# A two-layer decoder step on one core: the work between the layers shared out anew, and one output tile added earlier

## The chip, the core and the metric

The kernel runs on one core of a Trainium2 chip. The metric is the device time of one execution in microseconds; the time given for a kernel is the median of its runs. TensorE (PE) does the matrix products and the transposes, VectorE (DVE) and ScalarE (ACT) evict, split and combine, GpSimd (POOL) splits weights and updates states, SyncE (SP) and ScalarE issue the DMAs. The engines run side by side and wait for each other on semaphores.

## The reference

One inference step of a decoder trunk with two layers, for 1024 prompt tokens and 8 sample tokens (together 1032 columns) of width 1024:

```python
for l in range(DEPTH):
    h = rmsnorm(x, norm_mix[l])
    if l % 2 == 0:
        out = even_mixer(h, ...)        # pooling and short convolution
    else:
        out = mamba2_mixer(h, ...)      # convolution of width 4, chunked scan, gated group norm
    x = x + out
    x = x + mem_xattn(rmsnorm(x, norm_xa[l]), mem_k[l], mem_v[l], w_xa_q[l], w_xa_o[l])
y = rmsnorm(x, norm_final)
```

The change lies mostly in the passage from the attention of layer 0 to the mixer of layer 1: the sum `x`, its RMS norm, and the projection `h @ w_in` of the mixer, of which some columns are the step sizes `dt`, some the tensors B and C of four groups, some the scan's input `x` and some its gate `z`. The tensors x, B and C go through a causal convolution of width 4 whose last three inputs of the sample tokens come from `state_ssm_conv`. The scan's four groups are done one after the other, and each ends with an output product that is added to the residual.

## The kernel before, in words

Activations lie with channels on the partitions: `x` is 8 tiles of 128 channels by 1032 columns, worked in three pieces of 344. For precision each product is made of three passes: every operand is split into a rounded high part and the low rest (`w_hi`, `w_lo`, `h_hi`, `h_lo`), and high x high, high x low and low x high are summed in PSUM. A projection of one 128-column weight tile (`project`) is 8 steps of 9 products; its sum lies in one of two PSUM sets of three banks, `acc[0]` or `acc[1]`. Two more banks, `M0` and `M1`, take small things.

Weights go through two slots: SyncE loads `w_raw` when the slot's earlier split is done, a splitter makes `w_hi` and `w_lo`, TensorE takes the slot (`take`, line 773) and, with its first product on the new slot, marks the other as free (`w_used`). A `Tally` counts the slots and results alike on all engines, so that each engine knows by counting which semaphore value to wait for. In the first stage (keys and values of the memory) ScalarE makes the high parts and VectorE the low ones; after it GpSimd makes both (`split`, lines 664 and 667). The order on each engine is the order of the program text. The passage, engine by engine:

- **TensorE.** The last two output units of the attention (`out_unit`, product line 1090) give eight output tiles, alternately in `acc[0]` and `acc[1]`. `raw_pair` (product line 908) then makes two projections at once: the tile with the step sizes and the B tile of group 0. It does so from `x` with the gain but without the norm's scale, and the scale is multiplied into the results. The two share the steps: first step of one, first step of the other when its weight is split, then in turns. Between the steps lie the token sums of the squares (18 one-column products, line 873) and, later, the spreading of the reciprocal roots over the partitions (18 products, line 895). The C tile of group 0 follows (`project_part`, line 800), from the normed halves, in its midst the turning of the step-size rows (line 1331). After it TensorE waits for `dta` (step sizes times A), makes their running sums (line 1337), turns the stored convolution states (24 transposes, line 1342), turns the sums back (line 1346), makes the chunk totals (line 1348) and spreads sample values with 8x8 products (line 1355). Then group 0 begins: one projection (x tile 0), the turning of the sample columns of B and C (line 1411, behind the semaphore `s_conved`), four projections, and the scan's chunks.
- **ScalarE.** It makes the high parts and squares of each `x` tile, then the root (Sqrt) of the token sums and the copies of the spread scale `nscale`; then the normed high parts; then the chain of the step sizes (`dte`, `dtl`, `acs_r`, `acs_e`, `dab`, `cdec`, `toe`), and only behind it the convolution's end for B (SiLU), the eviction, first tap and SiLU for C, and SiLU of their sample columns (`sample_finish`, line 1859), which sets `s_conved`.
- **VectorE.** `raw_norm` adds the output tiles to `x` (`add_tile`, line 2169), sums the squares (line 2177), makes low parts (line 2194) and the reciprocals (line 2101), then `h`, `h_lo` from `nscale` (lines 2441 and 2436) with the two evictions of the pair (lines 2448 and 2452). `taps_of` adds the three other taps of a convolution (line 2464), `sample_taps` those of the sample columns (lines 2477 to 2483).
- **GpSimd.** `split(3)` makes the first three weights of layer 1 between the layers; the splits of the scan's groups follow.

At the end of the first three scan groups TensorE makes eight output tiles of four steps (`out_project`, product line 829), the first into `acc[1]`, then in turns. VectorE there first does the taps of the next group's C tile and its sample taps, and only then adds the eight tiles (`add_chunk((1, 0))`).

In the memory stage TensorE takes 32 weight tiles (`memory_tile`, product line 991), and between them turns other rows: those of `x` with tiles 1 to 8, the parameters with 9, the sample `x` with 10, the pool states with 11 and the conv states with 12.

## Time and profile before

| | |
|---|---|
| median of 3 runs | 2368.7 us (2368.44 to 2371.11) |
| time of the profiled execution | 2366.18 us |
| its span, first to last instruction | 2364.3 us |
| mean granted TensorE clock | 0.987 |
| TensorE busy, products | 2254.5 us (95%) |
| VectorE busy | 1269.1 us (54%) |
| GpSimd busy | 861.6 us (36%) |
| ScalarE busy | 697.5 us (30%) |

The span is that of the one profiled execution; its own device time is 1.9 us more. A granted clock of 1 is 2.4 GHz, 0.5 is 1.2 GHz. Products overlap in TensorE, so that the duration of one is longer than its distance to the next: the distance of two start times is the better price. In a timeline, a line with xN merges N instructions, and the bracket at its end gives the idle time of the engine before it and what ended that.

### The profile page before, as it was taken

Reading aid. Unit: us, or ns where it says so; the run is one execution under the profiler, and the core shown is the slowest. Engines: PE = TensorE matmul, PEld = TensorE weight load, DVE = VectorE, ACT = ScalarE, POOL = GpSimd, SP = SyncE. Lnnn points to the kernel's source line nnn. Section 1 sums busy time; section 2 is a strip of 40 time slices with the busy share of each in tenths; the row PEclk is TensorE's granted clock in tenths of the full one; section 3 lists DMA queues with packets and bytes.
Section 4 is the critical chain, followed back from the end, with each engine's and each line's share of the span. In section 5 each row is a group of like instructions: output and inputs, shape, how many; then the busy total and the mean of one; then the engine's idle time right before and its main releaser. Section 6 shows DMA issues by size and latency. Waiting matters only on the chain. (4 is left out here: it accounts for less than half of the span.)

```text
span 2364.3 us, 35243 instructions
## 1 busy us (share of the span) xinstructions
PE 2254.5 (95%) x14671; PEld 2165.2 (92%) x14671; DVE 1269.1 (54%) x2019; ACT 697.5 (30%) x1218; POOL 861.6 (36%) x442
## 2 busy tenths in 40 slices
PE   8999999999999999999889989999999999999997
PEld 7889999999999999998779889988988998899987
DVE  5654545323333338445764872676377367774456
ACT  5421110000000014223436442245234324342235
POOL 0014444344433434332323533443354344343321
PEclk9999999999999999999989999999999999999999
DMA  7641111111111113343203421332232224133332
GB/s 237 202 131 45 41 49 44 45 45 44 45 53 44 44 47 116 125 134 115 70 21 85 130 76 45 86 102 77 58 106 73 72 54 130 48 125 117 134 125 90
DMA packets 256639, 202.98 MB, mean 86 GB/s; under 512 B 7459, under 2 KB 239603, under 8 KB 255445
## 3 DMA queue, kind: packets, MB, share of 16 engines
q1 hardware_dynamic: 206302, 128.81, 18.7%
q10 hardware_dynamic: 50207, 72.35, 9.3%
q8 instruction: 92, 1.51, 0.3%
q14 instruction: 38, 0.31, 0.0%
HBM read 180.68 MB, written 21.14 MB: 85 GB/s over the span
## 5 line engine op out<-in xcount | busy, mean ns | idle before, releaser
L664 POOL TENSOR_TENSOR w_hi<-w_raw,zero 128x1024 fp32r<-128x1024 f32 x150 | 294.1, 1961 | 1163.4 <-PE acc L800 764.8
L800 PE MATMUL acc<-h_hi,w_hi 128*128 128x344 f32 x2472 | 553.4, 332 | 12.2 <-DVE q_lo L2316 4.3
L800 PE MATMUL acc<-h_lo,w_hi 128*128 128x344 f32 x2472 | 526.6, 321 | 0.0
L800 PE MATMUL acc<-h_hi,w_lo 128*128 128x344 f32 x2472 | 524.0, 320 | 0.0
L800 PEld LDWEIGHTS acc<-h_hi,w_hi 128*128 128x128 f32 x2472 | 414.2, 190 | 35.4 <-issue 24.5
L800 PEld LDWEIGHTS acc<-h_lo,w_hi 128*128 128x128 f32 x2472 | 419.6, 190 | 0.0
L800 PEld LDWEIGHTS acc<-h_hi,w_lo 128*128 128x128 f32 x2472 | 414.5, 189 | 0.0
L667 POOL TENSOR_TENSOR w_lo<-w_raw,w_hi 128x1024 fp32r<-128x1024 f32 x150 | 400.9, 2673 | 11.7
L2169 DVE TENSOR_TENSOR x<-acc,x 128x1032 f32<-128x1032 f32 x144 | 177.1, 1232 | 290.2 <-PE acc L829 227.9
L2464 DVE SCALAR_TENSOR_TENSOR xb<-raw,prm,xb 128x1024 f32<-128x1024 f32 x48 | 91.5, 1907 | 112.8 <-ACT xb L1848 111.7
L1875 ACT ACTIVATE dec<-dec,acs_p 128x128 f32<-128x128 f32 x256 | 78.1, 388 | 52.8 <-DMA dec<-acs_rows 52.4
L991 PE MATMUL acc<-m_hi,w_hi 128*128 128x256 f32 x256 | 75.7, 296 | 12.2 <-DVE w_lo L2114 11.0
L1727 ACT ACTIVATE prob<-M,mx,nrstd 128x256 f32<-128x256 f32 x64 | 36.2, 565 | 173.4 <-DVE mx L2346 141.1
L829 PE MATMUL acc<-y_hi,w_hi 128*128 128x344 f32 x384 | 81.3, 320 | 0.4 <-DVE y_lo L2302 0.4
L829 PE MATMUL acc<-y_hi,w_lo 128*128 128x344 f32 x384 | 81.6, 321 | 0.0
L829 PE MATMUL acc<-y_lo,w_hi 128*128 128x344 f32 x384 | 81.4, 320 | 0.0
L2114 DVE TENSOR_TENSOR w_lo<-w_raw,w_hi 128x1024 fp32r<-128x1024 f32 x35 | 43.0, 1228 | 68.6 <-ACT w_hi L1492 68.2
L2278 DVE TENSOR_TENSOR cv<-acc,c_sb 128x1032 f32<-128x1032 f32 x8 | 9.9, 1233 | 129.8 <-PE acc L800 129.8
L829 PE MATMUL acc<-o_hi,w_hi 128*128 128x344 f32 x288 | 63.4, 329 | 11.9 <-DVE x L2169 9.3
L991 PE MATMUL acc<-m_lo,w_hi 128*128 128x256 f32 x256 | 72.7, 284 | 0.0
L991 PE MATMUL acc<-m_hi,w_lo 128*128 128x256 f32 x256 | 72.7, 284 | 0.0
L1492 ACT ACTIVATE y_hi<-cy 128x1032 fp32r<-128x1032 f32 x8 | 8.5, 1068 | 199.2 <-DVE cy L2300 199.2
(379 smaller groups left out, 3975.0 us busy)
## 6 DMA issues: line engine op xcount, KB each, us to landing
w_raw<-in_w_in_even SPq DMA_DIRECT2D x48, 512.0 KB, 3.9
w_raw<-in_w_in_odd SPq DMA_DIRECT2D x41, 512.0 KB, 3.9
cache<-in_cache_mem_k ACTq DMA_DIRECT2D x16, 1024.0 KB, 7.7
cache<-in_cache_mem_v ACTq DMA_DIRECT2D x16, 1024.0 KB, 5.2
dec<-acs_rows ACTq DMA_DIRECT2D x32, 512.0 KB, 4.8
w_raw<-in_w_xa_k SPq DMA_DIRECT2D x16, 512.0 KB, 5.4
w_raw<-in_w_xa_v SPq DMA_DIRECT2D x16, 512.0 KB, 4.2
w_raw<-in_w_out_even SPq DMA_DIRECT2D x16, 512.0 KB, 3.7
```

Source lines behind the costliest of these rows:

```text
L664: pool.tensor_tensor(hi, raw_ap, zcol.to_broadcast([P, width]), ALU.add).then_inc(w_hi_done, 1)
L667: pool.tensor_tensor(lo, raw_ap, hi.bitcast(F32), ALU.subtract).then_inc(done, 1)
L800: ins = pe.matmul(acc[a][:, n * 512:n * 512 + CH], wt[:, s, w], mv[:, k, n * CH:(n + 1) * CH], start=(k == 0 and j == 0), stop=(k == KT - ...
L829: ins = pe.matmul(acc[a][:, n * 512:n * 512 + CH], wt[:, s, at:at + P], mv[:, k, n * CH:(n + 1) * CH], start=(k == 0 and q == 0), stop=(k ...
L991: ins = pe.matmul(acc[s][:, 1024:1024 + NM], wt[:, s, w], mv[:, k, :], start=(k == 0 and j == 0), stop=(k == KT - 1 and j == 2))
L1492: return act.activation(out, in_, ACT.Copy).then_inc(done, 1)
L1727: act.activation(prob[:, i % 2, :], MS[i % 2][:, 0:NM], ACT.Exp, bias=mx[:, i:i + 1], scale=nrstd[:, i:i + 1], accum_out=rsum[:, i:i + 1]) ...
L1875: ins = act.activation(dec[m % 3][:, e, :], dec[m % 3][:, e, :], ACT.Relu, scale=-1.0, bias=acs_p[:, c, h:h + 1])
L2114: dve.tensor_tensor(w_lo[:, u % 2, :], w_raw[:, u % 2, :], w_hi[:, u % 2, :].bitcast(F32), ALU.subtract)\
L2169: dve.tensor_tensor(t3(x[:, m, :]), a3(a), t3(x[:, m, :]), ALU.add).then_inc(moved[a], 1)
L2278: dve.tensor_tensor(t3(cv[:, i, 2:2 + T]), a3(a), t3(c_sb[:, :]), ALU.mult).then_inc(moved[a], 1)
L2464: ins = dve.scalar_tensor_tensor(out=dst[:, 0:TP], in0=raw[:, k:k + TP], scalar=sw[:, k, src:src + 1], in1=dst[:, 0:TP], op0=ALU.mult, op1 ...
```

## The change

Five things are done, all at once.

1. The first three weights of layer 1 are no longer split by GpSimd. ScalarE copies the high part (`scan_hi`), VectorE subtracts (`scan_lo`), each at a fixed place in its order: the first behind ScalarE's fourth tile and VectorE's fifth add, the second behind the eighth, the third behind the step-size rows. In `raw_pair` each of the two projections now begins with two steps.
2. The norm between the layers: in place of token sums, root, reciprocal and spread, TensorE multiplies a 128x128 matrix of ones with the sum of squares, which gives each token's sum on every partition; ScalarE takes Ln and then Exp with the factor -0.5.
3. The first projection of group 0 is made ahead of the wait for `dta`, and not at the start of group 0.
4. The convolution states are loaded in the memory stage, by three DMAs into a cleared buffer `sc3`, turned there by eight transposes with memory tile 13 and copied to `st_sc`; the 24 transposes and the copy in layer 1 go. Some buffers are placed elsewhere.
5. At the end of the first three scan groups VectorE adds the first output tile ahead of the C tile's taps, and the other seven behind the sample taps as so far.

The core of the diff (semaphore counts that only shift are left out):

```diff
@@ gpsimd
+            pool.memset(sc3[:, :], 0.0).then_inc(zeroed, 1)
...
-            split(3)
+            scan_units.extend(t.unit() for _ in range(3))
@@ tensor, raw_pair
-                part(0, s0, marks0, (0,))
+                part(0, s0, marks0, (0, 1))
                 s1, marks1 = take()
                 begin(1)
-                part(1, s1, [], (0,))
-                for k in range(1, KT - 3):
+                part(1, s1, [], (0, 1))
+                pe.wait_ge(sq_added, 14)
+                for i in range(2):
+                    pe.matmul(MS[i][:, :], one.to_broadcast([P, P]), nsum[:, i * 512:i * 512 + 512], start=True, stop=True)\
+                      .then_inc(scale_spread, 1)
+                for k in range(2, KT - 3):
                     part(0, s0, [], (k,))
                     part(1, s1, [], (k,))
-                    if k == 1:
-                        pe.wait_ge(sq_added, 14)
-                        token_sums(nsum, M0)
                     if k == 2:
-                        spread_rows(scales_at(3), 0)
+                        pe.wait_ge(scale_moved, 1)
+                        pe.matmul(M0[:, 0:NB], one.to_broadcast([P, P]), nsum[:, TP:T], start=True, stop=True).then_inc(scale_spread, 1)
@@ tensor, memory stage
-                pe.wait_ge(st_rows_in, 32)
+                pe.wait_ge(st_rows_in, 16 * 5)
...
+                elif u == 13:
+                    rows_in(12)
+                    for k in range(KT):
+                        ins = pe.transpose(acc[0][:, k * P:k * P + 88], sc3[0:88, k * P:(k + 1) * P], ident[0:88, 0:88])
+                    ins.then_inc(rows_turned, 1)
@@ tensor, before the scan
             project_part(0, s, marks, range(4, KT), 3 * KT)
+            project(1)
 
             pe.wait_ge(dt_made, 2)
...
-            begin(1)
-            pe.wait_ge(sc_loaded, 16)
-            for i in range(24):
-                ins = pe.transpose(acc[1][:, 32 * i:32 * i + 24], sc_rows[0:24, i * P:(i + 1) * P], ident[0:24, 0:24])
-            ins.then_inc(result, 1)
@@ tensor, ssm_group
-                project(1)
+                if g:
+                    project(1)
                 pe.wait_ge(s_conved, 2 * g + 1)
@@ scalar, memory stage, at u == 3
+                    for i in range(3):
+                        act.dma_start(sc3[32 * i:32 * i + 24, :],
+                                      ins["state_ssm_conv"][0].rearrange("b t c -> (b t) c")[:, i * D:(i + 1) * D]).then_inc(st_rows_in, 16)
@@ scalar, between the layers
-            act.dma_start(sc_rows[0:24, :], ins["state_ssm_conv"][0].rearrange("b t c -> (b t) c")).then_inc(sc_loaded, 16)
...
+            def scan_hi(i):
+                s, n = scan_units[i]
+                act.wait_ge(w_loaded[s], 16 * n)
+                act.wait_ge(w_used[s], n)
+                copy(w_hi[:, s, :], w_raw[:, s, :], mw_hi_done)
...
                 if j == KT - 1:
+                    scan_hi(1)
                     square()
...
+                if j == 3:
+                    scan_hi(0)
-            root(M0, scales_at(3), D)
-            scale_rows(nscale, 0)
+            for i in range(2):
+                act.wait_ge(scale_spread, i + 1)
+                act.activation(nscale[:, i * 512:i * 512 + 512], MS[i][:, :], ACT.Ln, bias=eps, scale=1.0 / D).then_inc(scale_moved, 1)
+            act.wait_ge(scale_spread, 3)
+            act.activation(nscale[:, TP:T], M0[:, 0:NB], ACT.Ln, bias=eps, scale=1.0 / D).then_inc(scale_moved, 1)
+            act.wait_ge(scale_moved, 3)
+            act.activation(nscale[:, :], nscale[:, :], ACT.Exp, scale=-0.5).then_inc(scale_moved, 1)
...
             for j in range(KT):
+                if j == 4:
+                    scan_hi(2)
                 act.wait_ge(h32_ready, KT + j + 1)
@@ vector, memory stage, at u == 13
+                    dve.wait_ge(rows_turned, 13)
+                    dve.tensor_copy(st_sc.rearrange("p (i k) r -> p k i r", i=3),
...
@@ vector, raw_norm
+                def scan_lo(i):
+                    s, _ = scan_units[i]
+                    dve.wait_ge(mw_hi_done, 35 + i + 1)
+                    dve.tensor_tensor(w_lo[:, s, :], w_raw[:, s, :], w_hi[:, s, :].bitcast(F32), ALU.subtract).then_inc(w_split[s], 1)
+
                 for m in range(KT):
                     add_tile(m, m % 2)
                     if m >= 2:
                         add_square(n_th, m - 1, nsum, nsq)
-                    if m in (3, 5, 7):
+                    if m in (3, 5):
                         low(m // 2 - 1)
+                    if m == 4:
+                        scan_lo(0)
+                scan_lo(1)
+                low(2)
                 add_square(n_th, KT - 1, nsum, nsq)
-                for j in (3, 4, 5):
-                    low(j)
-                scales(scales_at(n_th))
-                for j in (6, 7):
+                for j in range(3, KT):
                     low(j)
...
                         dve.tensor_tensor(t3(dt_rows[96:128, 0:T]), a3(a)[96:128], t3(nscale[96:128, :]), ALU.mult).then_inc(moved[a], 1)
+                        scan_lo(2)
@@ vector, ssm_group, first three groups
-                    taps_of(0, bc[:, 1, :], 21 + g, 6 * g + 8)
+                    t.next(0)
+                    add_tile(0, 1)
+                    taps_of(0, bc[:, 1, :], 21 + g, 6 * g + 8, counted=True)
                     sample_taps(bc, slice(17 + g, 24, 4), 2, 6 * g + 8)
-                    add_chunk((1, 0))
+                    for m in range(1, KT):
+                        add_tile(m, (m + 1) % 2)
```

## Rows read from the trace of the kernel before

**Rows 1.** The page's engine table: busy us (share of the span) xinstructions
```profile
PE 2254.5 (95%) x14671; PEld 2165.2 (92%) x14671; DVE 1269.1 (54%) x2019; ACT 697.5 (30%) x1218; POOL 861.6 (36%) x442
```

**Rows 2.** TensorE's waits, whole span: us in total, times, longest us
```profile
PE acc L829 <- DVE x L2169: 9.3, 3, 3.1
```

**Rows 3.** TensorE's timeline before the scan: start us, us, instructions [idle before <-releaser]
```profile
1159.90 0.73 PE L1090 MATMUL acc<-h_hi,w_hi 128*128 128x344 f32 x3 [2.15 <-DVE x L2169]
...
1171.85 1.23 PE L908 MATMUL acc<-ya_hi,w_hi 128*128 128x344 f32 x3 [4.46 <-POOL w_lo L667]
...
1178.28 1.97 PE L873 MATMUL M<-cst,nsum 128*128 128x1 f32 x18
...
1183.13 2.26 PE L895 MATMUL M<-table,rstd 128*128 128x128 f32 x18
...
1201.10 0.74 PE L800 MATMUL acc<-h_hi,w_hi 128*128 128x344 f32 x3 [1.31 <-POOL w_lo L667]
```

**Rows 4.** Stretches: us; busy of PE, PEld, DVE, ACT, POOL; TensorE's clock
```profile
1158.00:1167.00 9.00, 7.10 (x44) 6.95 (x45) 9.00 (x9) 5.59 (x6) 0.74 (x1) 1.00 0.21 58
...
1172.00:1177.00 5.00, 5.00 (x19) 5.00 (x20) 5.00 (x5) 0.00 (x0) 0.00 (x0) 0.56 0.38 105
...
1238.00:1241.00 3.00, 3.00 (x11) 3.00 (x12) 0.72 (x2) 2.10 (x4) 2.24 (x2) 0.50 0.01 3
```

**Rows 5.** Timelines of GpSimd and VectorE in the same stretch
```profile
1168.59 3.21 POOL L667 TENSOR_TENSOR w_lo<-w_raw,w_hi 128x1024 fp32r<-128x1024 f32 x1
...
1169.52 3.37 DVE L2194 SCALAR_TENSOR_TENSOR h_lo<-x,prm,h_hi 128x1032 fp32r<-128x1032 f32 x1
```

**Rows 6.** A stretch of four projections; then unit prices from the page's costliest groups
```profile
1251.00:1297.00 46.00, 45.66 (x291) 45.38 (x288) 18.40 (x17) 31.61 (x50) 19.16 (x9) 1.00 0.33 94
...
L2114 DVE TENSOR_TENSOR w_lo<-w_raw,w_hi 128x1024 fp32r<-128x1024 f32 x35 | 43.0, 1228 | 68.6 <-ACT w_hi L1492 68.2
...
L1492 ACT ACTIVATE y_hi<-cy 128x1032 fp32r<-128x1032 f32 x8 | 8.5, 1068 | 199.2 <-DVE cy L2300 199.2
```

**Rows 7.** TensorE's and ScalarE's timelines at the norm of the first scan group
```profile
1392.88 1.97 PE L1476 MATMUL acc<-t_sum,cst 128*128 128x344 f32 x6 [1.13 <-DVE t_sum L2652]
...
1396.04 1.28 ACT L2003 ACT_TABLE_LOAD   x1
```

**Rows 8.** Timelines of ScalarE and VectorE after the step sizes
```profile
1237.99 0.28 ACT L1899 ACTIVATE dab<-M 128x128 f32<-128x128 f32 x1 [7.71 <-PE M L1355]
...
1244.45 3.92 DVE L2464 SCALAR_TENSOR_TENSOR bc<-raw,prm,bc 128x1024 f32<-128x1024 f32 x3 [5.05 <-ACT bc L1848]
...
1249.46 0.20 ACT L1859 ACTIVATE bc<-bc 128x16 f32<-128x16 f32 x1
```

**Rows 9.** TensorE's timeline over the step sizes to the first of four projections
```profile
1222.70 3.62 PE L1337 MATMUL M<-table,dta 128*32 128x128 f32 x16 [5.10 <-DVE dta L2495]
...
1226.25 2.75 PE L1342 MATMUL acc<-table,sc_rows 24*128 24x24 f32 x24
...
1230.95 3.58 PE L1355 MATMUL M<-table,dt_all 8*64 8x8 f32 x64
...
1250.98 0.72 PE L800 MATMUL acc<-h_hi,w_hi 128*128 128x344 f32 x3
```

**Rows 10.** The memory stage: TensorE's timeline, and a stretch as in rows 4
```profile
62.50 0.98 PE L981 MATMUL acc<-table,st_rows 120*128 120x120 f32 x8
...
63.25 0.37 PE L991 MATMUL acc<-m_hi,w_hi 128*128 128x256 f32 x1
...
30.00:40.00 10.00, 10.00 (x89) 9.97 (x88) 7.66 (x9) 5.77 (x11) 0.00 (x0) 1.00 0.93 264
```

**Rows 11.** The first scan group's output tiles: timelines of TensorE and VectorE
```profile
1419.35 1.20 PE L829 MATMUL acc<-o_hi,w_hi 128*128 128x344 f32 x3 [3.09 <-DVE x L2169]
...
1411.49 5.58 DVE L2464 SCALAR_TENSOR_TENSOR bc<-raw,prm,bc 128x1024 f32<-128x1024 f32 x3 [3.33 <-ACT bc L1848]
...
1417.97 2.37 DVE L2169 TENSOR_TENSOR x<-acc,x 128x1032 f32<-128x1032 f32 x2
```

More of the change, by code:

```diff
@@ L178, in build @@
         st_conv = a("st_conv", [P, KT, NB * 2])
-        row_out = a("row_out", [P, D])
+        st_sc = Area((work_end - 2304) // 32 * 32)("st_sc", [P, 24, NB * 3])
+        row_out = Area(work + 68320)("row_out", [P, D])
+        sc3 = nc.alloc_sbuf_tensor_at("sc3", [P, D], F32, offset=x_rows_at + 48 * 1024)
         table_in = Area(work + 60 * 1024)("table_in", [P, C_N])
@@ L253, in build @@
         dsk = a("dsk", [P, 16])
-        st_sc = a("st_sc", [P, 24, NB * 3])
+        bcs = a("bcs", [P, 2, 2, N])
+        xd = a("xd", [P, XT, NB])
+        yss = a("yss", [P, XT, NB])
         bc = a("bc", [P, 2, T])
@@ L478, in scales_at @@
         def scales_at(n_th):
-            return n_th if n_th <= 3 else n_th + 1
+            return n_th
         def third(n):
@@ L492, in turned_rows @@
             return [acc[c - 1][:, 512:1024], acc[c - 1][:, 1024:1536]]
+        scan_units = []
         block = ctx.enter_context(nc.Block())
@@ L703, in _ @@
             pool.memset(sd[:, :], 1.0).then_inc(zeroed, 1)
-            pool.wait_ge(zeroed, 2)
+            pool.memset(sc3[:, :], 0.0).then_inc(zeroed, 1)
+            pool.wait_ge(zeroed, 3)
             for _ in range(35):
@@ L1465, in last_spread @@
                         pe.wait_ge(s_out_ready, G + 6)
-                        spread_rows(4, 6)
+                        spread_rows(3, 7)
                     out_scaled(last_sums, last_spread)
@@ L1904, in _ @@
             conv_tile(0, bc[:, 1, :], 20, 2)
-            t.next(1)
             sample_finish(bc, 1)
@@ L2150, in _ @@
                     scales(1)
+                    dve.wait_ge(rows_turned, 13)
+                    dve.tensor_copy(st_sc.rearrange("p (i k) r -> p k i r", i=3),
+                                    acc[0][:, 0:1024].rearrange("p (k m) -> p k m", k=KT)[:, :, 0:96]
+                                    .rearrange("p k (i r) -> p k i r", i=3)[:, :, :, 0:NB * 3]).then_inc(rows_moved, 1)
                 elif u == 15:
@@ L2430, in raw_norm @@
                 dve.memset(raw[:, 0:3], 0.0).then_inc(padded, 1)
-                dve.wait_ge(scale_moved, 3)
+                dve.wait_ge(scale_moved, 4)
                 dve.wait_ge(raw_read, 2)
@@ L2456, in _, with taps_of @@
             sw = prm[:, PRM_SW:PRM_SW + 96].rearrange("p (k j) -> p k j", k=4)
-            def taps_of(a, dst, src, n):
-                if n > 2:
+            def taps_of(a, dst, src, n, counted=False):
+                if not counted:
                     t.next(a)
@@ L2497, in _ @@
                                      op0=ALU.mult, op1=ALU.mult).then_inc(dt_made, 1)
-            t.next(0)
-            a, r, _ = t.next(1)
-            dve.wait_ge(result, r)
-            dve.tensor_copy(st_sc[:, :, :], acc[a][:, 0:24 * 32].rearrange("p (k m) -> p k m", m=32)[:, :, 0:NB * 3]).then_inc(moved[a], 1)
             dve.wait_ge(dt_step, 5)
@@ L2618, in ssm_group @@
                            .then_inc(t_added, 2 if i == 1 else 1)
-                    scales(4)
+                    scales(3)
                     return
@@ L2623, in ssm_group @@
                 t.next(1)
-                dve.wait_ge(scale_moved, 3 + g + 1)
+                dve.wait_ge(scale_moved, 4 + g + 1)
                 for i in range(XT):
```

16 lines of the change are left out of this document (6 added, 10 removed).

## The prediction

> **What bounds the kernel.** I read first the page's engine table: TensorE is busy for 95% of the span [rows 1], so a microsecond counts only where TensorE stands still or runs slowly. Then I read the list of what TensorE waits for. Among its longer entries three lie in this change: the add of an output tile in the scan's groups, 9.3 us in three waits [rows 2], the `dta` of the step sizes, 5.1 us at once [rows 9], and a GpSimd weight split, 4.46 us [rows 3]. Then I read TensorE's timeline from the last output tiles of the first attention to the first scan group [rows 3], the granted clock there [rows 4], and the other engines beside it.
>
> Three things are to be seen. First, two GpSimd splits hold TensorE for 4.46 and 1.31 us, and an add, late itself, for 2.15 us [rows 3]. Second, a VectorE instruction with both inputs in SBUF does not merely slow down beside a GpSimd split: it ends about 1.09 us after the GpSimd instruction that it overlaps, so 1.23 us become 3.37 [rows 5]. Third, after the wait of 4.46 us the clock is 0.56 for the next 5 us, and it is still 0.50 (1.2 GHz) when the next projection begins at 1238, until 1241; the wait of 2.15 us left it at full rate, 2.4 GHz [rows 4].
>
> **Unit prices.** Four projections of 72 products take all but 0.6 us of a window of 46 at full clock [rows 6], so one is 11.35 us, and one of its eight steps 1.42. A VectorE split is 1.23 us and a ScalarE copy of about that size 1.07 [rows 6]; of an output tile's adds, two take 2.37 [rows 11].
>
> **Part 1: three weights split by ScalarE and VectorE.** I replay the queues with these prices. Without the GpSimd split of 1152 to 1158, tile 4's add is done at 1156.8 and the wait of 2.15 us goes. With the first split (behind add 4) done at 1159.1, add 6 comes at 1163.75, so the pair of projections starts at 1163.9 instead of 1165.7. Two steps run, to 1166.75. The second weight: its slot is free only once the pair has started; add 7 ends at 1166.05, the copy at 1167.15, the subtraction at 1168.4. TensorE thus waits 1.75 us where it waited 4.46, and I expect no fall of the clock, which gives back the 2.16 us that six groups of products lost at the lower level. Queued behind the copy are the last square and the last half; the sum of squares is ready at 1170.8, TensorE comes for it at 1171.4. The third weight is split behind the step-size rows and is ready at 1190.2, just before the pair ends: the wait of 1.31 us goes.
>
> **Part 2: the norm by a product with ones.** The token sums (1.97) and the spread (2.26) [rows 3] go. In their place are two fp32 products of 512 columns: 1.97 us for three of 344 columns [rows 7] makes about 0.30 per pass, so 0.45 for 512, four passes 1.8 us, and an eight-column one, 0.25. About 2.1 us less. ScalarE turns Ln into Exp with a table load of 1.28 us between [rows 7]: the norm is ready at 1179.2. That is 2.8 us after the pair's third step, against 0.5 before, but 6.6 us earlier on the clock; five more steps of each projection cover it.
>
> The Trainium skill ("ScalarE: Activation LUTs", Table sets: the hidden batching unit) says that Ln and then Exp need one table load, since one set holds both. Rows 7 show a second load, and by the page the sum would be 1.3 us lower (rival D).
>
> The pair then ends at 1190.7 (before: 1199.8). The next projection is paced by the low halves from VectorE, which one GpSimd split (1191.3 to 1196.9) still blocks; it ends at 1208.1 against 1217.6. **Parts 1 and 2: 9.5 us gained.**
>
> **Part 3: one projection moved ahead of the `dta` wait.** It covers the 5.1 us: `dta` is ready at 1217.5, the projection ends at 1219.5. But it was also the cover of something else. TensorE's next instruction after the 8x8 products needs the first B and C tiles with the sample columns convolved. ScalarE and VectorE do that only after those products: from 1237.99 (first exponential) over a table load and 3.92 us of taps to 1249.66 [rows 8], 11.7 us, under the projection of 1237.88 to 1250.84. Now nothing stands there. From the end of the preceding projection (1217.6, where the `dta` wait begins) to the first of the next four (1250.98) it took 33.4 us [rows 9]. After: 11.4 for the projection; the `dta` products 1.9 at full clock (3.62 at half); the ScalarE copies of `acs_r` 1.25, so far hidden under the state transposes; transposes and totals 1.35 (some 2 at half clock, between the state transposes and the 8x8 products); the 8x8 products 7.15 at their present pace [rows 9]; 11.7 of waiting; 0.3 for the turning. That is 35.1 us: the state transposes are saved (2.75) and yet 1.7 us are lost. The wait lets the clock fall as others did; three us at 0.50 lost 1.5 and five at 0.56 lost 2.2 [rows 4]; after the longer wait I take 1.9, between them. **Part 3: 3.6 us lost.** Bounds: nothing lost if the clock holds and the products run faster, 6 us lost if the chain takes two more.
>
> **Part 4: states turned early.** In the memory stage, eight transposes more: between the start of the eight of `st_rows` and the next product lie 0.75 us [rows 10], and TensorE is dense there. VectorE's copy of 576 columns is shorter than an add of 1032 and lies beside a unit of some 3 us. GpSimd clears 128x1024 before the first square; that is wanted only at 21 us, so nothing. One load on ScalarE's queue becomes three, 0.4 us of issue each, in a queue that then waits for weights; their 288 KB go through DMA engines 93% busy at 264 GB/s [rows 10], which is 1.1 us if the weights behind them are late by as much. TensorE's wait is now for five loads instead of two, issued near 33 us and wanted at 62: nothing. **Part 4: 1.8 us lost**, between nothing and 4. The old load and the moved buffers free nothing on the path.
>
> **Part 5: the first output tile added ahead of the convolution.** In each of the first three groups TensorE waits 3.1 us before its third output tile, because the tile in that bank is added only behind taps and sample taps [rows 11]. The tile is there at about 1410.2; VectorE idles until 1411.49, when the taps can start. The add (1.23) fits in that gap to 0.1 us, so the wait goes. What is queued behind the add are the taps; the next bank's add comes at 1419.2, wanted at 1421.9: 2.7 us of slack. The clock, low after two of the three waits, cost 1.3 and 1.6 us more. **Part 5: 9.3 + 2.9 = 12.2 us gained**; between 8 (one group misses) and 13.
>
> **The sum.** -9.5 + 3.6 + 1.8 - 12.2 = -16.3 us. The profiled execution took 2366.18 us (span 2364.3), so it becomes 2349.9. That execution lies 2.5 us under the median of 2368.7; on that footing I forecast 2352.4 us.
>
> **Rivals.**
> A. The bare wait of part 3 is shorter than I think, because the convolution can start earlier. For it: its inputs lie ready early. Against: ScalarE's order is fixed and puts it behind the 8x8 products. Without wait and slow clock, 13.6 us less: 2339. Chance 5%.
> B. VectorE becomes the bound in part 1. It is the busiest engine beside TensorE there, three splits are added to it, and two of TensorE's first waits hang on it. If the second weight comes 3 us later, the 2.7 us and the 2.16 of clock stay lost, and the pair's later steps wait for late halves too, some 2: 2359. Chance 12%.
> C. Slower. After the bare wait the clock stays at 1.2 GHz under dense work. It costs half a microsecond per microsecond; only beyond 32 us of such work is the gain of 16 gone, and 46 us lie there (four projections): 23 - 1.9 us more, 2374. For it: the clock was still at 0.50 at 1241, though TensorE had worked since 1222.7. Against: those were small products, and dense work brought it back in 3 to 5 us both times [rows 4]. Chance 2%.
> D. No table load between Ln and Exp: 2351. Against it speak all pairs of that kind in the trace. Chance 3%.
> E. The change doesn't do what it says in the groups: the tile's add is late and pushes the taps, and only the first part counts: -4.1, 2365. Against: it fits in all three groups' idle time. Chance 4%.
>
> My forecast has the remaining 74%. Its own bounds (part 3 from 0 to 6 lost, part 4 from 0 to 4, part 5 from 8 to 13) give about 2345 to 2359; with B and half of the smaller cases I take 2343 to 2361. About 0.2%, 4.7 us, is what a measurement of this kernel can tell from no change. Faster by more: forecast, A, B and D, less a little for stacked errors, 91%. Within it: E and the rest of B, 6%. Slower: C and what I overlook, 3%.
>
> **What would show it.** Right, if no `w_lo` from GpSimd appears among TensorE's waits in the pair, if the norm is ready near 1179 and the pair ends near 1191; if the `dta` wait is gone but a wait of about 12 us on the sample's convolution stands before the transposes of `bc`, followed by some 4 us at half clock; if the three waits of 3.1 us before the third tile are gone, and the first scan group starts about 4 us earlier. Wrong, if that bare wait is missing (then it is A), or if the three waits are still there in another bank.

## The result, and the profile after

The changed kernel takes 2348.48 us (median of 4 runs, 2344.25 to 2350.58) against 2368.57 for the kernel before on the same chip: ratio 0.9912, interval 0.9895 to 0.993, so 16.6 to 24.9 us less. 2352.4 was predicted, with a range of 2343 to 2361. The profiled execution is the fastest of its runs, 2344.25 us with a span of 2342.4; differences between it and the trace of before are therefore taken stretch by stretch.

The page's engine table after (columns as in [rows 1]):

```profile
PE 2238.9 (96%) x14625; PEld 2150.5 (92%) x14625; DVE 1279.7 (55%) x2021; ACT 701.7 (30%) x1220; POOL 847.5 (36%) x437
```

TensorE's list of waits, for the whole span and (last row) for 1400 to 1900; columns: total us, times, longest.

```profile
PE M L1418 <- ACT bc L1884: 11.8, 1, 11.8
...
PE acc L832 <- DVE x L2197: 3.0, 3, 1.0
```

The 5.1 us for `dta` [rows 9] and the GpSimd splits [rows 3] are gone. A bare wait of 11.8 us has come, as foreseen. The add of an output tile, 9.3 us in three waits before [rows 2], has not vanished: 3.0 us are left, 1.0 in each group.

TensorE's timeline from the pair of projections to the first of the four (waits in brackets):

```profile
1161.86 0.71 PE L911 MATMUL acc<-ya_hi,w_hi 128*128 128x344 f32 x3 [0.41 <-issue]
...
1166.45 0.75 PE L911 MATMUL acc<-ya_hi,w_hi 128*128 128x344 f32 x3 [1.51 <-DVE w_lo L2448]
...
1169.40 1.88 PE L928 MATMUL M<-nsum,cst 128*128 128x512 f32 x4
...
1196.67 0.74 PE L803 MATMUL acc<-h_hi,w_hi 128*128 128x344 f32 x3 [1.82 <-DVE h_lo L2470]
...
1200.28 1.23 PE L803 MATMUL acc<-h_hi,w_hi 128*128 128x344 f32 x3 [1.29 <-DVE h_lo L2470]
...
1217.86 1.93 PE L1348 MATMUL M<-table,dta 128*32 128x128 f32 x16
...
1220.95 0.68 PE L1352 MATMUL M<-table,acs_r 32*128 32x32 f32 x8 [1.16 <-ACT acs_r L1499]
...
1222.19 2.03 PE L1361 MATMUL M<-table,dt_all 8*64 8x8 f32 x64
1224.08 3.00 PE L1361 MATMUL M<-table,dta 8*64 8x8 f32 x64
...
1238.83 0.59 PE L1418 MATMUL M<-table,bc 128*8 128x128 f32 x2 [11.75 <-ACT bc L1884]
```

Against [rows 3] the second weight costs 1.51 us instead of 4.46, and two products with ones (1.88 together) and a small one (0.29) stand where sums and spread took 1.97 and 2.26. New are two waits for low halves of the C tile's projection, 1.82 and 1.29. The 8x8 products take 4.9 us (1222.19 to 1227.08); before they took 6.99 (1230.95 to 1237.94), and the prediction had 7.15. Three stretches show where the clock was low (columns as in [rows 4]):

```profile
1196.00:1204.00 8.00, 6.04 (x22) 5.60 (x23) 7.91 (x8) 3.96 (x6) 0.00 (x0) 0.59 0.21 59
...
1224.00:1227.00 3.00, 3.00 (x72) 2.98 (x70) 0.00 (x0) 0.00 (x0) 0.00 (x0) 0.63 0.00 0
1238.00:1242.00 4.00, 3.17 (x13) 3.09 (x14) 1.23 (x5) 2.81 (x4) 2.07 (x2) 0.52 0.51 203
```

It fell behind the waits for low halves, fell again during the 8x8 products ahead of the bare wait, and was still low when the four projections began. The cause of the first is in VectorE's and GpSimd's timelines (a row of each):

```profile
1192.16 3.31 DVE L2475 SCALAR_TENSOR_TENSOR h<-x,prm,nscale 128x1032 f32<-128x1032 f32 x1
...
1191.11 3.27 POOL L669 TENSOR_TENSOR w_lo<-w_raw,w_hi 128x1024 fp32r<-128x1024 f32 x1
```

The same instruction takes 1.28 us without a GpSimd split beside it; here it ends at 1195.47, 1.09 us after the split's 1194.38, the pattern of [rows 5]. Those 1.09 us are nearly all of its usual 1.28, so by these rows it is held up until the split ends, rather than slowed.

The 1.0 us left in each group: VectorE's timeline, the two halves of a GpSimd split beside it, TensorE's fourth output tile, which takes the bank of the second, and (last two rows) two sample taps in the kernel before.

```profile
1396.99 1.23 DVE L2197 TENSOR_TENSOR x<-acc,x 128x1032 f32<-128x1032 f32 x1 [2.00 <-PE acc L832]
1398.33 5.59 DVE L2499 SCALAR_TENSOR_TENSOR bc<-raw,prm,bc 128x1024 f32<-128x1024 f32 x3
1403.84 1.90 DVE L2512 TENSOR_TENSOR s_prod<-st_sc,prm 128x48 f32<-128x48 f32 x1
...
1406.02 2.17 DVE L2514 TENSOR_TENSOR s_last<-s_keep,prm 128x16 f32<-128x16 f32 x1
...
1403.41 2.27 POOL L666 TENSOR_TENSOR w_hi<-w_raw,zero 128x1024 fp32r<-128x1024 f32 x1 [3.21 <-PE acc L832]
1405.76 2.39 POOL L669 TENSOR_TENSOR w_lo<-w_raw,w_hi 128x1024 fp32r<-128x1024 f32 x1
...
1409.80 0.74 PE L832 MATMUL acc<-o_hi,w_hi 128*128 128x344 f32 x3 [1.01 <-DVE x L2197]
...
1416.99 0.20 DVE L2477 TENSOR_TENSOR s_prod<-st_sc,prm 128x48 f32<-128x48 f32 x1
...
1417.46 0.18 DVE L2479 TENSOR_TENSOR s_last<-s_keep,prm 128x16 f32<-128x16 f32 x1
```

The first add now stands ahead of the taps. TensorE therefore goes on without a wait and takes the next weight earlier, which frees a slot, and GpSimd's split of 1403.4 to 1408.2 falls beside the sample taps. Two of them, 0.20 and 0.18 us before, take 1.90 and 2.17: each ends some 0.05 us behind the half of the split that it overlaps (1405.68 and 1408.15), so the 1.09 us of the long instructions is no constant. The add of the second tile behind them ends at 1409.7, where 1408.8 was wanted.

### The profile page after: what moved, and what is told of

It is laid out like the page before. It is cut to its first block and busy times, and to the rows that moved or that the text cites. A ratio compares the mean times of both kernels' runs of the same rounds, so it can differ in the third digit from the quotient of the medians.

```text
span 2342.4 us, 35150 instructions
## 1 busy us (share of the span) xinstructions
PE 2238.9 (96%) x14625; PEld 2150.5 (92%) x14625; DVE 1279.7 (55%) x2021; ACT 701.7 (30%) x1220; POOL 847.5 (36%) x437
## 3 DMA queue, kind: packets, MB, share of 16 engines
q8 instruction: 92, 1.51, 0.3%
## 5 line engine op out<-in xcount | busy, mean ns | idle before, releaser
L666 POOL TENSOR_TENSOR w_hi<-w_raw,zero 128x1024 fp32r<-128x1024 f32 x147 | 289.2, 1967 | 1157.6 <-PE acc L803 813.3
L669 POOL TENSOR_TENSOR w_lo<-w_raw,w_hi 128x1024 fp32r<-128x1024 f32 x147 | 391.2, 2661 | 11.6
```

The source lines that it names most:

```text
L666: pool.tensor_tensor(hi, raw_ap, zcol.to_broadcast([P, width]), ALU.add).then_inc(w_hi_done, 1)
L669: pool.tensor_tensor(lo, raw_ap, hi.bitcast(F32), ALU.subtract).then_inc(done, 1)
```

## The experiments

Each kernel was timed in five rounds beside the kernel before on its chip. An interval is some 3 to 5 us wide to each side, and single executions differ by some 4 us in layer 0 alone, which no edit touches, so smaller differences are read from stretches of the traces. Three stretches serve: from the attention's last turning (`so`, near 1138) to the turning of the step-size rows; from there to the first turning of x in group 0 ("the passage"); and from one turning of `bc` to the next ("a group"). Passage: before 90.2 us, changed 91.8; the kernels of runs 4 and 5 have the changed kernel's code there and take 92.6 and 91.8.

**1. The C tile convolved early.**

```diff
@@ scalar
+            conv_in(0, 2, bc[:, 1, :], 20)
+            conv_finish(bc[:, 0, :], 16, 1)
+            conv_finish(bc[:, 1, :], 20, 2)
+            sample_finish(bc, 1)
             act.wait_ge(acs_rowed, 2)
...
-            conv_finish(bc[:, 0, :], 16, 1)
-            conv_tile(0, bc[:, 1, :], 20, 2)
-            sample_finish(bc, 1)
@@ tensor, ssm_group
+                if not g:
+                    project(0)
+                    pe.wait_ge(dt_made, 3)
                 pe.wait_ge(s_conved, 2 * g + 1)
...
-                for a in (0, 1, 0, 1):
+                for a in (0, 1, 0, 1)[0 if g else 1:]:
@@ vector, behind dta
+            taps_of(0, bc[:, 1, :], 20, 2)
+            sample_taps(bc, slice(16, 24, 4), 2, 2)
             dve.wait_ge(dt_step, 5)
...
-            taps_of(0, bc[:, 1, :], 20, 2)
-            sample_taps(bc, slice(16, 24, 4), 2, 2)
             dve.wait_ge(dt_step, 8)
```

> The changed kernel, with the C tile's convolution and the sample columns of B and C moved ahead of the copies of acs_r on ScalarE and ahead of acs_p on VectorE, and the turns of bc put behind the first of the four projections (they share a bank with a VectorE read). Theory: the bare wait of 11.75 us is nothing but the order of ScalarE's and VectorE's queues; both stand idle from about 1208 and 1213 to 1220. Then the wait goes, the four projections start some 11.5 us earlier at full clock (1.4 us more), and the time falls by about 13 us against the changed kernel, to about 2335.5. Rival: another wait takes its place before the four projections' end (weights split by GpSimd, the first x tile's convolution), and half or less is seen: 2342 or more.

2339.51 us against 2367.34 (ratio 0.9886, 0.9865 to 0.9908), between theory and rival. The passage takes 84.5 us, 7.3 less than in the changed kernel. The bare wait is gone, so it was the order of the queues. What came instead (TensorE's timeline, then stretches):

```profile
1283.38 0.66 PE L1375 MATMUL M<-table,xb 128*128 128x128 f32 x4 [2.77 <-ACT xb L1883]
```
```profile
1222.00:1228.00 6.00, 4.84 (x79) 4.20 (x80) 1.15 (x5) 3.88 (x6) 0.00 (x0) 0.96 0.12 22
1228.00:1234.00 6.00, 6.00 (x86) 5.98 (x85) 0.71 (x2) 0.83 (x3) 1.02 (x1) 0.50 0.01 3
1234.00:1240.00 6.00, 6.00 (x28) 6.00 (x28) 4.02 (x4) 3.71 (x5) 3.32 (x2) 0.68 0.87 261
```

A wait of 2.77 us for the last x tile, whose convolution ScalarE does behind a decay; and the clock fell to 0.50 while TensorE was busy for 6.00 of 6.00 us. The only wait shortly ahead of it is one of 1.16 us, for `acs_r`. The 8x8 products run from 1226.28 to 1232.25, and the clock falls at 1227.6, 1.3 us into them. The half clock is then not the price of the bare wait alone, as I had it: it begins in the small products.

**2. Part 3 undone.**

```diff
-            project(1)
-
             pe.wait_ge(dt_made, 2)
...
-                if g:
-                    project(1)
+                project(1)
                 pe.wait_ge(s_conved, 2 * g + 1)
```

> The changed kernel with part 3 alone undone: the projection stands again behind the 8x8 products. Prediction: part 3 lost 3.6 us, so this gains 3.6: 2344.9, the wait on dta returns and the one on the sample's convolution goes. Theory from the trace of the changed kernel: the passage lost nothing there (the four projections start 12.0 us earlier than before, 9.7 of it from ahead of the passage, 2.0 from the run's first part); what this gains is only the clock at the four projections, some 1.4 us, less what the products lose by running slowly behind the dta wait: between 2346 and 2349. Rival: part 3 paid by itself, 2352 or more.

2342.18 us (0.9898, 0.9879 to 0.9917), 3 to 6 less than the changed kernel by the ratios and by the medians; the two intervals overlap, so the trace has to decide. There the passage takes 87.4 us, 4.4 less: 0.8 of them up to the end of the C tile's projection, 3.0 from there to the first of the four projections (29.5 against 32.5), 0.6 in the four. The prediction's sign and its size, 3.6, hold; my reading of the two traces ("lost nothing there") was wrong, for it compared the changed kernel with one in which the wait for `dta` was longer. TensorE's timeline here:

```profile
1210.47 0.85 PE L1346 MATMUL M<-table,dta 128*32 128x128 f32 x3 [3.70 <-DVE dta L2527]
```

With parts 1 and 2 in place, the wait that the moved projection covers is 3.70 us and no longer 5.1; the 11.8 that it uncovers are the same.

**3. Parts 3 and 4 undone.** The three early loads, the eight transposes and the copy leave the memory stage; load, 24 transposes and copy stand between the layers again, as in the kernel before. TensorE's part:

```diff
-                elif u == 13:
-                    rows_in(12)
...
+            begin(1)
+            pe.wait_ge(sc_loaded, 16)
+            for i in range(24):
+                ins = pe.transpose(acc[1][:, 32 * i:32 * i + 24], sc_rows[0:24, i * P:(i + 1) * P], ident[0:24, 0:24])
+            ins.then_inc(result, 1)
             pe.wait_ge(acs_r_ready, 2)
```

> The changed kernel with parts 3 and 4 undone: the convolution's states are loaded and turned between the layers again. To be compared with the run that undoes part 3 alone. Prediction: part 4 lost 1.8 us in the memory stage; with it undone that comes back, and 24 transposes (2.75 us at half clock) come back between the layers, half of them under the copies of acs_r: within 1 us of the other run. Theory from the trace: the memory stage's end doesn't move (its later weights set it), so only the transposes come back: 1.5 us more than the other run, and the first projection of layer 0 starts within 0.7 us of 139.5.

2341.27 us (0.9889, 0.9869 to 0.991), 0.9 from the run without part 3, not to be told from it. The passage takes 87.8 us, against 87.4: the transposes cost less than half a microsecond there. The second expectation failed: the first projection of layer 0 starts earlier, at 135.27 us.

```profile
135.27 0.74 PE L804 MATMUL acc<-h_hi,w_hi 128*128 128x344 f32 x3 [2.92 <-DVE w_lo L2135]
```

From the first turning of a key tile (`kt_out`, near 21 us) to that projection it takes 114.4 us here and 118.2 in the kernel before, the two without the early states, and between 118.2 and 123.3 in the twelve others. The two means differ by 3.6 us, but each set scatters by 4 to 5. What part 4 costs is not shown: the medians say 0.9, the stretch 3.6, and neither is clear of the scatter.

**4. Part 5 undone.**

```diff
-                    t.next(0)
-                    add_tile(0, 1)
-                    taps_of(0, bc[:, 1, :], 21 + g, 6 * g + 8, counted=True)
+                    taps_of(0, bc[:, 1, :], 21 + g, 6 * g + 8)
                     sample_taps(bc, slice(17 + g, 24, 4), 2, 6 * g + 8)
-                    for m in range(1, KT):
+                    for m in range(KT):
```

> The changed kernel with part 5 alone undone: the first output tile is added behind taps and sample taps again, in three groups. Prediction: 12.2 us more, 2360.7, with three waits of 3.1 us and a fall of the clock behind two of them. Theory from the trace: a wait of 1.0 us stays in each group of the changed kernel, so part 5 is worth only what the waits and the clock differ by, about 9 us: 2357.5. Rival: what the groups gained is the scatter between two executions, 2352 or less.

2361.19 us (0.9972, 0.9958 to 0.9986): 12.7 more than the changed kernel by the medians, 14.2 by the ratios, the prediction's 12.2 and not my later 9. The groups take 218.0, 213.0 and 214.6 us against 210.9, 211.0 and 209.4: 14.2 together. The waits differ by 3 x 2.1 = 6.3 us; the other 7.9 go with the clock, whose means over the three groups are 0.97, 0.99 and 0.98 against 0.99, 0.99 and 1.00. TensorE's third tile and a stretch over it:

```profile
1413.10 1.20 PE L832 MATMUL acc<-o_hi,w_hi 128*128 128x344 f32 x3 [3.07 <-DVE x L2197]
```
```profile
1405.00:1425.00 20.00, 16.93 (x90) 16.67 (x89) 9.87 (x11) 13.04 (x32) 6.37 (x3) 0.83 0.21 63
```

In the changed kernel the wait of 1.01 us leaves the clock at 1.00 over the same stretch.

**5. The second tile's add ahead of the sample taps too.**

```diff
+                    add_tile(1, 0)
                     sample_taps(bc, slice(17 + g, 24, 4), 2, 6 * g + 8)
-                    for m in range(1, KT):
+                    for m in range(2, KT):
```

> The changed kernel with the second output tile also added ahead of the sample taps (not of the taps). Theory: the 1.0 us that TensorE still waits in each of three groups comes from two sample taps that last 1.90 and 2.17 us instead of 0.2 because a GpSimd split of a weight, freed earlier now, runs beside them; the add behind them is late. With the add ahead of them the three waits go: 3 us less, 2345.5. Rival: the taps themselves (5.59 us), drawn out by the same split, are late enough, and the waits stay or move to the next bank: 2348.

2339.44 us (0.9885, 0.987 to 0.9901): 6 to 9 less than the changed kernel, more than expected. The three waits are gone from the list, and the groups take 209.6, 208.2 and 208.2 us, 5.4 less together. One sample tap still takes 2.17 us, and nobody waits for it:

```profile
1404.91 1.23 DVE L2197 TENSOR_TENSOR x<-acc,x 128x1032 f32<-128x1032 f32 x1
...
1407.09 2.17 DVE L2514 TENSOR_TENSOR s_last<-s_keep,prm 128x16 f32<-128x16 f32 x1
```

**6. Part 1 undone** and **7. part 2 undone**, the latter with the old order of VectorE's low halves around the reciprocal.

```diff
@@ 6: gpsimd; all scan_hi and scan_lo go
-            scan_units.extend(t.unit() for _ in range(3))
+            split(3)
@@ 7: tensor and scalar
-                for i in range(2):
-                    pe.matmul(MS[i][:, :], one.to_broadcast([P, P]), nsum[:, i * 512:i * 512 + 512], start=True, stop=True)\
-                      .then_inc(scale_spread, 1)
+                token_sums(nsum, M0)
...
+                        spread_rows(scales_at(3), 0)
...
+            root(M0, scales_at(3), D)
+            scale_rows(nscale, 0)
```

> The changed kernel with part 1 alone undone: GpSimd splits the three weights between the layers again. By the prediction's terms the waits of 2.15, 2.7 more on the second weight with 2.16 of clock behind it, and 1.31 on the third come back: 8.3 us, 2357. Theory from the trace of the changed kernel (waits of 1.5 us only, the pair's start 3.9 us earlier than before, 2.0 of it from the run's first part): the same, 7 to 9 us. Rival: the earlier norm alone carries parts 1 and 2, since the C tile's projection is paced by VectorE's low halves, which come when the norm is ready: 4 us or less, 2352.

> The changed kernel with part 2 alone undone: token sums, root, reciprocal and spread instead of the products with ones (and the two last low halves behind the reciprocal again). By the prediction's terms 2.1 us of TensorE come back and the norm is later by about as much: 2350.6. Theory: the spread waits for VectorE's reciprocal, which stands behind VectorE's low halves and the two splits; with those splits on VectorE the spread comes later than before, TensorE waits, and the time rises by 4 to 6: 2353. Rival: no difference, for VectorE paces the next projection either way: 2349 or less.

Without part 1: 2354.93 us (0.9945, 0.9932 to 0.9959), 6 to 8 more than the changed kernel. From `so` to the step-size rows it takes 63.7 us instead of 56.3: 7.4. Its waits show the terms:

```profile
PE acc L911 <- POOL w_lo L669: 3.0, 1, 3.0
...
PE acc L1100 <- DVE x L2192: 2.2, 1, 2.2
PE acc L803 <- POOL w_lo L669: 2.1, 1, 2.1
```

Without part 2: 2351.16 us (0.9924, 0.991 to 0.9937), some 3 more; the interval overlaps with the changed kernel's. The same stretch takes 58.6 us, 2.4 more, with no new wait: the products alone (1.96 and 2.26 against 1.88 and 0.29), as the prediction's term had it. The wait on the reciprocal that my theory named isn't there. At the `dta` products 1.1 are left: the C tile's projection waits 2.5 us for low halves instead of 3.1, so it seems paced by them in both.

**8. A fourth weight split by ScalarE and VectorE.**

```diff
-            scan_units.extend(t.unit() for _ in range(3))
+            scan_units.extend(t.unit() for _ in range(4))
...
+                if j == 6:
+                    scan_hi(3)
...
                 again_low(KT - 1)
+                scan_lo(3)
...
-                split(6)
+                split(6 if g else 5)
```

> The changed kernel with a fourth weight (of the projection ahead of dta) split by ScalarE and VectorE too, in place of GpSimd's split from 1188.8 to 1194.4. Theory: that split draws out VectorE's next two instructions from 1.22 and 1.28 to 2.93 and 3.31 us, and TensorE waits 1.82 and 1.29 us for the low halves, with a fall of the clock behind. Without it these waits go and the clock holds: 4 to 5 us less, 2344. Rival: the split costs VectorE what it saves, since it stands in the same queue: 1 us or less, 2348.

2343.74 us (0.9897, 0.9881 to 0.9912), 4 to 5 less, as the theory had it, though the interval overlaps with the changed kernel's. The waits for low halves shrink from 3.1 us to one of 0.8, and VectorE's `h` and `h_lo` are back at 1.29 and 1.23 us. The `dta` products come 4.4 us earlier after `so`, of which 1.6 are lost again up to the turning of x: the clock falls sooner in the 8x8 products (0.65 over 1218.5 to 1221.0, their first 2.5 us, where the changed kernel's first 1.8 had 1.00).

**9 to 12. Putting the pieces together.** Run 10 adds experiments 1, 5 and 8 together; runs 11 and 12 build on it, run 9 on experiment 1 alone. Runs 9, 10 and 11 put the first two decays ahead of the first x tile on ScalarE, and runs 9, 11 and 12 spread the small products. Run 12 also takes four more splits from GpSimd and moves two decays (its expectation names only the third): the second stands beside the taps of the first x tile, the third beside those of the third. The core of the edits:

```diff
@@ tensor, group 0, first of the four projections (runs 9, 11 and 12)
-                    project(0)
+                    s, marks = take()
+                    begin(0)
+                    for k in range(KT):
+                        project_part(0, s, marks, (k,))
+                        if k < 4:
+                            heads_part(k)
@@ gpsimd and scalar, group 0 (run 12)
+            scan_units.extend(t.unit() for _ in range(8))
...
+                split(6 if g else 1)
...
+                    if not g and i < 3:
+                        scan_hi(5 + i)
```

> The kernel of the run that convolves the C tile early, with the 128 small 8x8 products no longer in one run but 32 behind each of the first four steps of the projection that follows, and with the first two decays on ScalarE ahead of the first x tile. Theory: in that run the clock fell to 0.50 some 4 us into the small products, without any wait behind them, and stayed there for 6 us of dense work; it is the run of small products that lets it fall. Spread, the clock holds: some 5 us of clock back in the projection and 2 in the products, and with the decays out of ScalarE's way the wait of 2.8 us before the last x tile goes: 9 less than that run, 2330.5. Rival: the clock falls all the same (small products count as little wherever they stand), and only the 2.8 us go: 2336.5 or more.

> The C tile convolved early with the first two decays ahead (small products still in one run), the second add ahead of the sample taps, and the fourth weight split by ScalarE and VectorE, together. Theory: the gains lie at different places and add up: from the 2339.5 of the first of them, 2.8 for the wait on the last x tile, 4 for the adds (1.0 us of wait and some 0.4 of clock in three groups), 3.1 for the fourth weight: 2329.6. Rival: what the fourth weight gains ahead of the passage is lost again in it, since the passage is set by another engine's chain: 2333.

> The same with the small products spread over the projection too. Theory: the clock holds through the passage, 6 to 7 us less than with the products in one run: 2323. Rival: the clock falls all the same: 2329 or more.

> The kernel with all three edits and the small products spread, in which ScalarE and VectorE split the next four weights as well (eight in all), and the third decay stands beside the taps of the x tile instead of ahead of it. Theory: with the clock held, the taps of the x tiles fall beside GpSimd's splits (5.8 to 7.4 us instead of 3.9 each), so that ScalarE's chain over the four x tiles is late by 9.2 us; without GpSimd's splits the taps take 3.9 again, the wait goes, and the spreading is worth the 6 us of clock that the trace shows: from the 2328.7 of the kernel with the products in one run to about 2323. Rival: the splits load ScalarE and VectorE by as much as they spare them, a wait of several us stays: 2329 or more.

| | us | ratio and interval | passage, us |
|---|---|---|---|
| 9: as 1, products spread, decays ahead | 2347.15 | 0.9919 (0.9905 to 0.9934) | 88.5 |
| 10: 1, 5, 8 and decays ahead, products in one run | 2328.69 | 0.9851 (0.9834 to 0.9868) | 80.8 |
| 11: as 10, products spread | 2341.1 | 0.989 (0.9871 to 0.9909) | 87.1 |
| 12: as 11, eight weights without GpSimd, decays moved | 2325.02 | 0.982 (0.9797 to 0.9843) | 74.1 |

Run 10 came out as its theory had it (2329.6). Runs 9 and 11 came out where their rivals put them, but not for the rivals' reason: in run 9 the clock did what the theory said, and the time did not. Its stretches, to be held against those of experiment 1:

```profile
1222.00:1228.00 6.00, 4.85 (x59) 4.25 (x58) 0.42 (x1) 2.73 (x4) 2.88 (x2) 1.00 0.35 99
1228.00:1234.00 6.00, 6.00 (x88) 5.32 (x86) 0.00 (x0) 3.51 (x9) 1.38 (x1) 1.00 0.91 273
1234.00:1240.00 6.00, 6.00 (x64) 5.97 (x64) 1.63 (x4) 3.93 (x12) 0.00 (x0) 1.00 0.02 5
```

Full clock throughout; but then VectorE's taps of an x tile, GpSimd's split and TensorE's next need read:

```profile
1242.57 7.11 DVE L2514 SCALAR_TENSOR_TENSOR xb<-raw,prm,xb 128x1024 f32<-128x1024 f32 x3 [4.45 <-ACT xb L1884]
...
1242.05 1.89 POOL L667 TENSOR_TENSOR w_hi<-w_raw,zero 128x1024 fp32r<-128x1024 f32 x1 [12.66 <-PE acc L804]
1244.02 3.26 POOL L670 TENSOR_TENSOR w_lo<-w_raw,w_hi 128x1024 fp32r<-128x1024 f32 x1
...
1284.99 1.11 PE L1378 MATMUL M<-table,xb 128*128 128x128 f32 x4 [9.17 <-ACT xb L1891]
```

The three taps take 7.11 to 7.46 us instead of 3.92, for three of the x tiles, and ScalarE's last x tile is 9.17 us late. In run 10 the taps of the four tiles take 3.93, 5.28, 6.12 and 4.35 us, and no wait stands before the turning of x.

The splits are not the whole cause. The spreading moves the last small product itself to a later place, and ScalarE's `dab`, the second decay and the first x tile stand behind it. In runs 10 and 11, which differ in the spreading alone (the wait of 9.18 us is in run 11 too), `dab` starts at

```profile
1227.88 0.26 ACT L1939 ACTIVATE dab<-M 128x128 f32<-128x128 f32 x1
...
1234.31 0.28 ACT L1946 ACTIVATE dab<-M 128x128 f32<-128x128 f32 x1 [3.91 <-PE M L1363]
```

which is 10.1 and 14.4 us behind the copies of `acs_r`. Counted from these copies, run 11 has ScalarE's last x tile ready 6.8 us later than run 10; 4.3 of them are there before the first tap.

Run 12 takes those splits from GpSimd and moves the second and third decay beside taps; the wait is gone:

```profile
1239.05 3.93 DVE L2523 SCALAR_TENSOR_TENSOR xb<-raw,prm,xb 128x1024 f32<-128x1024 f32 x3 [1.02 <-ACT xb L1886]
...
1275.08 0.60 PE L1378 MATMUL M<-table,xb 128*128 128x128 f32 x4
```

The taps of the first three tiles take 3.93 us (those of the fourth, beside the one split left to GpSimd and a state update behind it, 6.46), no wait stands before the turning of x, and the passage is 6.7 us shorter than in run 10, close to the 6 expected. In the medians run 12 lies 3.7 us below run 10; their intervals overlap. How much of the 9.17 us the splits made and how much the decays' places, run 12 does not separate. Nor does it show that the spreading pays: the same kernel with the products in one run was not made, and 1.5 of the 6.7 us lie in the wait for `acs_r` (1.16 us, 2.66 in run 10). Runs 10 and 12 beat the changed kernel, by 20 and 23 us in the medians, 14 and 22 by the ratios.

## Why the prediction was right, point by point

**Parts 1 and 2: right.** 9.5 us gained was the term. From `so` to the end of the C tile's projection the traces differ by 9.0 us. Undone alone, part 1 gives back 7.4 us of the stretch up to the step-size rows and part 2 gives back 2.4. Of the details, the second weight's wait is 1.51 (predicted 1.75) and the table load between Ln and Exp is there, 1.28 us, against rival D:

```profile
1174.55 1.28 ACT L1851 ACT_TABLE_LOAD   x1
```

The Trainium skill ("ScalarE: Activation LUTs", Table sets: the hidden batching unit) has one load serve Ln and the Exp behind it; the trace of this kernel shows a second one between them, and the row decides. Rival B didn't come: in the pair VectorE kept up. The GpSimd split from 1188.8 that I let stand beside VectorE's low halves cost two waits, 3.1 us together, and a clock of 0.59 behind them; the prediction had the pacing, but not the clock.

**Part 3: right in sign and mechanism, its parts mis-sized.** Predicted 3.6 us lost; undone, the stretch behind the C tile's projection is 3.6 shorter. The size is luck in part, for the bare stretch lost 3.0 (1.7 predicted) and the clock behind it 0.6 (1.9 predicted). The bare wait came at 11.75 us (predicted 11.7) and its cause is shown by experiment 1. "8x8 products 7.15 at their present pace" was the wrong term: 4.9, since they began at full clock. Against it the cover was worth less, 3.7 instead of 5.1. In run 2 `dta` follows the step-size rows by 15.5 us, much as before (15.7), but the C tile's projection, which waits for low halves, ends 11.8 us behind them and no longer 10.6: two parts priced apart that act on one wait. And the half clock that I put down to the wait begins ahead of it, in the small products.

**Part 4: inside its bounds, not measured better.** 1.8 us predicted, 0.9 by the medians, 3.6 by the memory stage's own stretch, neither clear of the scatter.

**Part 5: the total right, for a partly wrong reason.** 12.2 us predicted, 12.7 to 14.2 measured by undoing it; between the traces of before and after, the stretch from the first turning of x to the end of the third group differs by 10.9. But "the wait goes" fell short: 1.0 us of 3.1 stays in each group, in the next bank, where I had counted "2.7 us of slack". The step that failed is that slack, reckoned with taps and sample taps at their old durations. The earlier add moved TensorE, TensorE moved GpSimd, and the split fell on the sample taps. What was to show the forecast wrong, the waits "still there in another bank", came true to a third. The clock made up for it, which is luck: a wait of 1.0 us did not lower it, while three of 3.1 cost some 8 us of clock with them, where 2.9 had been reckoned.

**The sum.** Predicted -16.3, measured -20.1 by the medians (by the interval 16.6 to 24.9). The two profiled spans differ by 21.9 us, and the stretches say where: 2.0 ahead of `so`, where only part 4 acts, and that against it (scatter); 9.0 from there to the end of the C tile's projection; 10.9 from the first turning of x to the end of the third group. Between the C tile and that turning, where 3.6 were to be lost, the traces differ by next to nothing: the stretch of 33.4 us took 32.5 (35.1 predicted), and the four projections 46.8 instead of 46.2. So the first scan group (its first turning of x) begins 9.3 us earlier behind `so`, and not the 4 that were given as a sign.

The term that fell short is thus part 3's place in the sum. Parts 1 and 2 shorten that stretch too, and the prediction had put this at nothing. In run 3, where TensorE's instructions there are those of the kernel before, it takes 29.8 us and not 33.4: the wait for `dta` is 3.7 us instead of 5.1, and behind it the clock is back at 1.00 for a while (over 1209 to 1212), where in the kernel before it stays at 0.50 from 1222.7 to 1238. What parts 1 and 2 won there, part 3 lost again.

Rival A fell with the bare wait, rival E with experiment 4; rival C too: the clock in the four projections was back at 1 within some 3 us of their start.

## What to carry to other kernels

Before you use work as a cover, ask what it covers now; a wait uncovered by a move is often only the order of another engine's queue, and mending that order (experiment 1) was worth more than the move. A tile evicted earlier also moves the engines that wait for it, so reckon the slack of the next bank with the neighbours where they will be, not where they were. Where VectorE and GpSimd both work on SBUF, try giving the split to VectorE and ScalarE, at a fixed place in their order: each of the runs in which GpSimd's splits left VectorE's neighbourhood gained (the change against 6; 8, by less than its interval can tell; 12, with the decays moved as well).

## What the runs showed that I had not expected

In this kernel TensorE's clock falls in the run of 128 small products although TensorE is busy all the time: 0.50 over six us at 6.00 busy in experiment 1, and 1.00 in run 9, behind an equal wait of 1.15 us, with the same products in four lots between the steps of a projection. And a kernel whose clock comes back sooner can lose time: run 11, at half clock from 1221.7 to 1225.2, is 12.4 us slower in the medians than run 10, at half clock from 1219.4 to 1233.0. Counted from the copies of `acs_r`, GpSimd's splits beside the x tiles come 3.1 us earlier in it, as TensorE does, and the taps of the first x tile 4.3 us later, behind the last of the spread products; so the two meet. Which of the two shifts cost more, no run separates.
